# One of five lo subtractions per weight product moves from VectorE to GpSimd

## What was changed

The lo part of form q = 6 of every gate and up run (the last of the three `part_lo`) is no longer made by VectorE. GpSimd makes it, in a new function `last_lo` that it runs through for all runs of a network ahead of its lo parts for the down weights. New semaphores count it, and the waits of the loads and of TensorE's part 6 follow.

```diff
@@ FFN semaphores
-                         "up_sums_lo gate_done ...
+                         "up_sums_lo gate_last_lo up_last_lo gate_done ...
@@ sync
             def gate_read(u):
                 sp.wait_ge(FFN["gate_sums"], 4 * u + 4)
-                sp.wait_ge(FFN["gate_lo"], 3 * u + 3)
+                sp.wait_ge(FFN["gate_lo"], 2 * u + 2)
+                sp.wait_ge(FFN["gate_last_lo"], u + 1)
...
@@ gpsimd
+            def last_lo(which, u):
+
+                slot = (GSLOT if which == "gate" else USLOT)[6]
+                at = 3 + (0 if which == "gate" else 4)
+                r = raw[:, :, :].rearrange("p a (h n) -> p (a h) n", n=4 * P)
+                pool.wait_ge(FFN[f"{which}_hi"], 5 * u + 5)
+                pool.tensor_tensor(slots(wlo, wxl, slot, 1), r[:, at:at + 1, :],
+                                   slots(whi, wxh, slot, 1).bitcast(F32), ALU.subtract)\
+                    .then_inc(FFN[f"{which}_last_lo"], 1)
+
             def ffn(n):
 
                 f = FFN
+                for u in range(NU * n, NU * n + NU):
+                    last_lo("gate", u)
+                    last_lo("up", u)
                 for g, (z, dh) in enumerate(GROUPS):
@@ vector
             def part_lo(which, u, part):
-                quad, q = ((0, 0), (1, 3), (3, 6))[part]
+                quad, q = ((0, 0), (1, 3))[part]
...
-                dve.wait_ge(f[f"{which}_hi"], 5 * u + (1, 3, 5)[part])
+                dve.wait_ge(f[f"{which}_hi"], 5 * u + (1, 3)[part])
...
                     if first:
                         part_lo(which, u, 1)
                         sums_lo(which, u, 1)
-                        part_lo(which, u, 2)
                     combine(which, s, b0, 0)
                     combine(which, s, b0, 1)
@@ tensor
                 def ready(q):
-                    if q in (0, 3, 6):
-                        pe.wait_ge(f[f"{which}_lo"], 3 * u + 1 + q // 3)
+                    if q in (0, 3):
+                        pe.wait_ge(f[f"{which}_lo"], 2 * u + 1 + q // 3)
+                    elif q == 6:
+                        pe.wait_ge(f[f"{which}_last_lo"], u + 1)
```

More of the change, by code:

```diff
@@ L216, in hybrid_step @@
         FFN = semaphores("ffn", "gate_loaded up_loaded gate_sums up_sums gate_hi up_hi gate_lo up_lo gate_sums_lo "
-                         "up_sums_lo gate_done up_done gate_m1 up_m1 gate_c up_c silu prod stored forms forms_hi forms_lo "
+                         "up_sums_lo gate_last_lo up_last_lo gate_done up_done gate_m1 up_m1 gate_c up_c silu prod stored forms forms_hi forms_lo "
                          "spilled0 spilled1 again back act_loaded0 act_loaded1 act_loaded2 act_loaded3 act_hi act_lo "
@@ L486, in gate_read @@
                 sp.wait_ge(FFN["gate_sums"], 4 * u + 4)
-                sp.wait_ge(FFN["gate_lo"], 3 * u + 3)
+                sp.wait_ge(FFN["gate_lo"], 2 * u + 2)
+                sp.wait_ge(FFN["gate_last_lo"], u + 1)
             def up_read(u):
                 sp.wait_ge(FFN["up_sums"], 4 * u + 4)
-                sp.wait_ge(FFN["up_lo"], 3 * u + 3)
+                sp.wait_ge(FFN["up_lo"], 2 * u + 2)
+                sp.wait_ge(FFN["up_last_lo"], u + 1)
             def store_act(s):
```

## The program it belongs to

```python
D_MODEL, D_FF, SEQ, DEC_SEQ = 1024, 2816, 1024, 32

def _rmsnorm(x, g):
    xf = x.astype(F32)
    y = xf * lax.rsqrt(jnp.mean(xf * xf, axis=-1, keepdims=True) + EPS)
    return (y * g.astype(F32)).astype(x.dtype)

def _swiglu(x, w_gate, w_up, w_down):
    return (jax.nn.silu(x @ w_gate) * (x @ w_up)) @ w_down

x = x + 0.5 * _swiglu(_rmsnorm(x, g_f1), w_g1, w_u1, w_d1)
...                                   # projections, attention, w_out
x = x + 0.5 * _swiglu(_rmsnorm(x, g_f2), w_g2, w_u2, w_d2)
x = _rmsnorm(x, g_fin)
```

## The kernel as it stood

| | before |
|---|---|
| median of 3 runs | 2205.35 us |
| profiled execution, its time | 2204.8 us |
| profiled execution, its span | 2202.7 us |
| PE busy | 2078.8 us (94%) |
| DVE busy | 1306.8 us (59%) |
| ACT busy | 887.7 us (40%) |
| POOL busy | 347.2 us (16%) |
| mean granted TensorE clock | 0.973 |
| PE matmuls from 1500 to 1600 us (second network, half 0) | 768 |
| DVE busy from 1500 to 1600 us | 93.17 us |
| POOL busy from 340 to 480 us (first network, half 1) | 0.00 us |

### Profiler output for the unedited kernel

How to read it: one execution, slowest core, us unless ns; L and a number is a source line. 1 busy time by engine, 2 the same in 40 slices (tenths; PEclk the granted TensorE clock), 3 DMA queues, 4 the chain that set the end, 5 groups by cost and what they waited for, 6 DMA issues and landing times. The chain is left out here.

```text
span 2202.7 us, 37580 instructions
## 1 busy us (share of the span) xinstructions
PE 2078.8 (94%) x15174; PEld 1968.3 (89%) x15174; DVE 1306.8 (59%) x2276; ACT 887.7 (40%) x1479; POOL 347.2 (16%) x175
## 2 busy tenths in 40 slices
PE   5999999999999979999999889889999999999996
PEld 5999999999999979776876669889999999999996
DVE  7999657985330064644644554399985688733103
ACT  5445233444221241455555561154442344433113
POOL 0000000004443424101101212000000000254430
PEclk8999999999999989999999889999999999999997
DMA  6444324448542226321121134225432344674222
GB/s 219 127 134 128 93 60 124 126 137 306 164 132 90 65 99 49 88 70 45 52 71 25 46 128 152 88 69 145 136 105 71 90 143 118 212 262 156 88 67 89
DMA packets 273020, 251.57 MB, mean 114 GB/s; under 512 B 28809, under 2 KB 214793, under 8 KB 272337
## 3 DMA queue, kind: packets, MB, share of 16 engines
q1 hardware_dynamic: 272848, 249.17, 38.0%
HBM read 199.34 MB, written 49.80 MB: 113 GB/s over the span
## 5 line engine op out<-in xcount | busy, mean ns | idle before, releaser
L252 PE MATMUL banks<-hforms_hi,w_hi 128*128 128x264 f32 x2112 | 601.4, 285 | 22.4 <-issue 17.4
L253 PE MATMUL banks<-hforms_lo,w_hi 128*128 128x264 f32 x2112 | 601.1, 285 | 0.0
L254 PE MATMUL banks<-hforms_hi,w_lo 128*128 128x264 f32 x2112 | 599.1, 284 | 0.0
L806 POOL TENSOR_TENSOR w_lo<-w_raw,w_hi 128x1024 fp32r<-128x1024 f32 x88 | 219.5, 2497 | 1332.7 <-ACT w_hi L1012 1332.7
L252 PEld LDWEIGHTS banks<-hforms_hi,w_hi 128*128 128x128 f32 x2112 | 397.9, 188 | 28.2 <-issue 21.1
L254 PEld LDWEIGHTS banks<-hforms_hi,w_lo 128*128 128x128 f32 x2112 | 397.4, 188 | 0.0
L253 PEld LDWEIGHTS banks<-hforms_lo,w_hi 128*128 128x128 f32 x2112 | 396.6, 188 | 0.1
L254 PE MATMUL banks<-acts_a,w_lo 128*128 128x264 f32 x896 | 256.2, 286 | 0.0
L252 PE MATMUL banks<-acts_a,w_hi 128*128 128x264 f32 x896 | 254.2, 284 | 1.7 <-DVE acts_a L1527 1.7
L253 PE MATMUL banks<-acts_a,w_hi 128*128 128x264 f32 x896 | 254.9, 285 | 0.0
L1012 ACT ACTIVATE w_hi<-w_raw 128x1024 fp32r<-128x1024 f32 x88 | 93.2, 1059 | 347.9 <-PE banks L254 306.3
(11 more groups left out here) (257 smaller groups left out, 4212.9 us busy)
## 6 DMA issues: line engine op xcount, KB each, us to landing
w_raw<-in_w_ffn_down SPq DMA_DIRECT2D x88, 512.0 KB, 4.2
w_raw<-in_w_ffn_gate SPq DMA_DIRECT2D x76, 512.0 KB, 5.2
w_raw<-in_w_ffn_up SPq DMA_DIRECT2D x76, 512.0 KB, 5.1
act_rows<-act_f SPq DMA_DIRECT2D x44, 528.0 KB, 2.8
acts_f<-act_rows SPq DMA_DIRECT2D x44, 528.0 KB, 5.3
xT<-x_spill SPq DMA_DIRECT2D x3, 4224.0 KB, 16.6
w_raw<-in_w_in SPq DMA_DIRECT2D x20, 512.0 KB, 6.1
x_spill<-xT SPq DMA_DIRECT2D x4, 2112.0 KB, 8.7
```

The lines of the kernel that those rows point to most:

```text
L252: eng.matmul(out, w_hi, x_hi, start=first, stop=False, skip_group_check=added)
L253: eng.matmul(out, w_hi, x_lo, start=False, stop=False, skip_group_check=added)
L254: return eng.matmul(out, w_lo, x_hi, start=False, stop=last, skip_group_check=added)
L806: pool.tensor_tensor(wlo[:, e % 4, :], raw[:, e % 4, :], whi[:, e % 4, :].bitcast(F32), ALU.subtract)\
```

## Measured

The kernel now needs 0.55% more time.

The change makes the kernel slower: 2219.06 us median against 2205.78 us, ratio 1.0055 (95% interval 1.0042 to 1.0067), +13.3 us, from five runs of each. One run of the changed kernel took 2718.36 us at a granted clock of 0.698, against 0.974 or 0.975 in its others, and isn't in the ratio. The profiled executions differ by 12.5 us of span (2215.2 against 2202.7).

The account below looks back on a forecast made before the run. The prediction took TensorE to bound the gate and up stages, with VectorE limiting half-0 gate products. Saving 0.6 to 0.8 us per pair, eight pairs, two networks, made 10 to 13 us: 2193 us, range 2184 to 2200.

Parts of the forecast that it names:

- VectorE bounds the half-0 gate products, where TensorE's part 6 waits for combine step 2: Half-0 gate products: TensorE's part 6 waits for VectorE's combine step 2; each pair of products loses about 1.6 us.
- Taking the subtraction off VectorE is worth 0.60 to 0.80 us per pair of products, 10 to 13 us: Half-0 stretch: the subtraction takes 0.60 us of VectorE's unbroken row; its removal gains 10 to 13 us over both networks.
- The prediction's own count: Half-0 gate product: at 0.121 us a matmul from the 112.12 release, part 6 could have begun at 122.3 us.
- GpSimd is idle in these stages, so its longer subtraction hides: Gate and up stages: GpSimd's subtraction takes about 1.25 us, hidden because part 6 comes 8.7 us into the product.
- The way to the other side: Forms pairs: GpSimd and VectorE hinder each other at memory, 0.65 us net lost each, about 2215 us; slower, chance 0.05.

## Review

### Why the prediction was wrong

The main cause: GpSimd's subtraction and VectorE's instructions with two SBUF inputs stop each other. Each of the 76 moved subtractions takes 0.684 us off VectorE and costs its other instructions 1.04 us. In the stretches where VectorE is 93% busy and TensorE waits for it (the eight pairs on half 0 alone, once in each network), that makes the kernel slower: with GpSimd filling the slot with zeros for 1.70 us, instead of reading two tensors for 1.38, the kernel took 2200.61 us against 2207.14 before; with the subtraction it is 13.3 us slower than before.

Point by point:

- *VectorE bounds the half-0 gate products, where TensorE's part 6 waits for combine step 2.* Right. All of the loss lies in the two half-0 stretches (+5.6 and +7.0 us, against 12.5 of span), most of it at that wait and a new one. With GpSimd's share limited to the later runs the kernel took 2209.47 us against 2208.68.
- *Taking the subtraction off VectorE is worth 0.60 to 0.80 us per pair of products, 10 to 13 us.* The direction was right, the term at least twice too large. With the subtraction made by neither engine the waits fell from 1.33 to 1.06 and from 0.70 to 0.42 us, about 0.28 a pair, and the two stretches by 5.0 us. VectorE's row of work ahead of combine step 2 was unbroken, but combine step 1 stood in it, only just behind its own release by TensorE. Before:

```profile
118.25 0.42 DVE L1416 TENSOR_TENSOR m_m<-m,banks 128x264 f32<-128x264 f32 x1
```

With the subtraction gone, step 0 comes 0.60 us earlier, but step 1 waits 0.24 us for TensorE and starts 0.66 us behind step 0 instead of 0.34. The prediction's own count would have shown it: at 0.121 us a matmul the part that step 1 waits for ends 48 matmuls after VectorE's release at 112.12 us, at 117.9, so step 1 could move up by no more than about 0.3 us.
- *GpSimd is idle in these stages, so its longer subtraction hides.* This step failed. It is right for TensorE: a subtraction made from 115.80 to 117.09 us is needed at 124.81. It is wrong for VectorE: the sum put nothing for what GpSimd's reading does to it, and that cost VectorE's other instructions 1.04 us for each subtraction and the two stretches 17.6 us.
- *The way to the other side, with a chance of 0.05 for "slower": VectorE stands still while GpSimd works, 0.65 us net per pair, about 2215 us.* This is what happened, at +0.34 to +0.39 us per gate product and another 0.51 in every fourth product; four products, two pairs, took 45.02 us instead of 43.58, 0.72 a pair. It was set aside on one row: a 264-column instruction that takes 432 ns in the down stage, beside GpSimd. That instruction reads one input from PSUM, and such instructions don't grow in the changed kernel either (0.42 us at 115.66, beside a GpSimd subtraction). The trace of the kernel before held the right row, VectorE's subtraction of two SBUF tensors in the same down stage. Its instances (duration ns min/median/max):

```profile
L1527 DVE TENSOR_TENSOR acts_a<-acts_f,acts_a x28: 1243/2578/2851, 505.5 to 2018.9; 128x1056 fp32r<-128x1056 f32 x28
```

Two of them, on VectorE's timeline:

```profile
1905.89 1.25 DVE L1527 TENSOR_TENSOR acts_a<-acts_f,acts_a 128x1056 fp32r<-128x1056 f32 x1
...
1983.61 2.58 DVE L1527 TENSOR_TENSOR acts_a<-acts_f,acts_a 128x1056 fp32r<-128x1056 f32 x1 [7.58 <-ACT acts_a L1000]
```

And GpSimd's, beside the second:

```profile
1982.68 2.40 POOL L806 TENSOR_TENSOR w_lo<-w_raw,w_hi 128x1024 fp32r<-128x1024 f32 x1 [3.49 <-ACT w_hi L1012]
```

One shape, one operation, 1243 ns at best and 2578 at the median. The one of 2.58 us begins while GpSimd reads two SBUF tensors (1982.68 to 1985.08 us) and ends 1.11 us behind GpSimd. The one of 1.25 us begins between two GpSimd subtractions, 0.07 us behind the end of the first, and the next of them, begun 0.78 us behind it, takes 2.73 us instead of 2.40. That was to be seen before the change.

In sum, the removal gives 5.0 us and GpSimd's reading takes 17.6 (the changed kernel's stretches against those with the subtraction on neither engine), +12.6. Of this about 1.3 us is one product at the second network's start at a lower clock (granted 0.50 from 1454.6 to 1456 us, after a wait of 2.14 us): it took 15.8 us from wait to wait (1454.66 to 1470.44), where the first network's, with an equal wait at its end, took 14.5 (49.03 to 63.55). A start like that also came in the first networks of two other kernels, with the subtraction on neither engine and on both, so whether it belongs to the change stays open.

### What to carry to other kernels

An idle GpSimd isn't free help for a busy VectorE. Before elementwise work is moved there, look at what VectorE executes meanwhile: inputs in SBUF on both sides mean that the two take turns, and the move can cost VectorE more than it takes off (1.04 us against 0.68 here, which made the kernel 13.3 us slower). To test for it in a trace, take one shape of VectorE instruction with both inputs in SBUF and compare its shortest with its median duration beside GpSimd; an instruction with a PSUM input says nothing.

### What the runs showed of the hardware

- TensorE restarted 0.10 us after the end of the VectorE instruction that it waited for when two semaphore waits (beside that for the forms of x) stood ahead of that part's matmuls, and 0.26 us when three did. With three, a kernel that was otherwise the same ran 0.7 us longer in the half-0 stretch of its second network.
- With the subtraction on both engines, TensorE's granted clock fell to 0.50 after a wait of 2.18 us in an otherwise full stretch (108.5 to 110 us, matmuls 0.22 us apart instead of 0.12). It fell so after four of the eight waits of that length, at about 1.5 us each (24.02 us instead of 22.49 to the next such wait), so a longer VectorE row can cost more than its own length.
